# Padded input rows, a mean square summed ahead of TensorE, and w_out's low parts behind the last maxima

## The chip, the cores and the metric

One Trainium2 chip, all 8 of its cores. The time is device microseconds of the slowest core. The kernel has two inputs of 512 tokens; four cores work on each, a core on 128 of its tokens, and each computes what it needs of the keys and values by itself.

## What is computed

One encoder layer and a last RMSNorm, in float32. Cut to what matters:

```python
h = rms_norm(x, norm_attn_g)
proj = h @ w_in                      # 1024 x 2304
ya = global attention, 8 heads of 64, 2 key heads, rope, 512 keys
yb = neighbourhood attention, 8 heads of 64, 256 candidate keys a core, learned bias
y = concat([rms_norm(ya, out_norm_a_g), rms_norm(yb, out_norm_b_g)])
x = x + y @ w_out                    # 1024 x 1024
u = square(relu(rms_norm(x, norm_mlp_g) @ w_up))     # 1024 x 4096
x = x + u @ w_down                   # 4096 x 1024
out = rms_norm(x, final_norm_g)
```

## The kernel before

**Split operands.** Each float32 operand of a product is a high part (a cast to fp32r, by ScalarE) and a low part (value minus high part, by VectorE); a product is three matmuls (`three`, L533 to L535). The weights come in 96 pieces of 128 rows by 1024 columns (the first 8, with x, are narrower), numbered in the order of use: x with the key and value columns of group A (IN_KV, 8 pieces), w_in (IN_QA, IN_QK, IN_V), w_out (OUT, 8 pieces: OUT to OUT + 3 for group B, the rest for group A), then w_up and w_down in four chunks (UP, DOWN). Each engine runs its own list, written out by hand, and they meet at semaphores only. ScalarE's `split(n)` (L866 for w_out, with the row gain of the output norm in it, L868 for the others) waits for the landing of piece n and for TensorE's having used piece n - 8 (`w_used`), and casts it. VectorE's `split(n)` (L1081 for w_out, L1084 for the others) waits for that and writes the low part. TensorE's `wait_piece(n)` waits for the low parts up to n (`lo_ready`), so both lists must take the pieces in one order. SyncE issues all transfers in order of the pieces; each waits until its slot's last piece has been used, and the 8 late slots wait until the first piece of w_out has been.

**x's pieces.** `xkv` holds, on each row of the model's width, 512 tokens' values, 256 columns of w_in and the gain: X_ROW = 769 floats, one row behind the other, 3076 bytes each. 8 transfers take 128 rows each (L488), and the first ScalarE and VectorE work (`x_hi`, `x_lo`) and the first projection go with them.

**Attention.** Sixteen heads ("units") in 8 pairs, group B first. TensorE's `scores(i)` makes a pair's scores; VectorE's `row_maxes(i)` takes two maxima (L1211 for B, L1204 for A), ScalarE's `exponents(i)` the two exponentials (L943, L947); TensorE's `turn_probs(b)` (L634) turns block b of the probabilities into a bank, `keep_turned(b)` copies it out (ScalarE the even blocks, L959, VectorE the odd ones, L1224), and `values_b`, `values_a` (L646, L660) multiply by the values. Two banks take the turned blocks, so block b waits for the copy of block b - 2. `invert_sums` and `widen_inverses` (VectorE), `scale_rows` (TensorE, L671), `keep_scale` (ScalarE, L963) and `scale_y` (VectorE, L1242) divide by the row sums. ScalarE's `yT_high` (L977) and VectorE's `yT_low` (L1248) split y, which stands already turned.

**The output product.** The norm of y is applied behind it: y is multiplied unscaled, and each group's product gets its own factor when it is added to x1. For the factor `square_y` squares y (ScalarE, L967), `mean_square` (TensorE, L678) multiplies the four 128-column blocks of the squares by a column of ones in four accumulating products, and `root_y` (ScalarE, L972) and a reciprocal (VectorE, L1287, L1295) finish it. TensorE does out_b(0) and (1), mean_square(B), out_b(2) and (3), mean_square(A), then group A's 4 pieces for the left half and for the right half. VectorE adds B's product to x1 in two halves (L1292) and A's in four quarters (`finish_x1`, L1307). `turn_x1` (TensorE, L779) turns a quarter of x1, `x1T_high` (ScalarE, L1020) and `x1T_low` (VectorE, L1314) split it, and the up product (`up`) needs these parts. TensorE turns the first two quarters behind pieces 1 and 2 of the right half, the others behind the first pieces of the up product. VectorE's list from here is:

```python
finish_x1(0)
split(UP[0] + 1)
x1T_low(0)
x1T_low(1)
finish_x1(1)
splits(UP[0] + 2, UP[0] + 4)
x1T_low(2)
x1T_low(3)
```

and then the other pieces of w_up and w_down in order, among them two waits for the sum behind each chunk's relu.

Of the kernel before, what the change touches and what calls it, by code (L numbers as in the profile page):

```python
# [57 lines left out]
X_ROW = SEQ + KV + 1  # L58
IN_KV = 0
# [130 lines left out]
def x_rows_layout(tokens, w_in, gain):  # L190

    return np.concatenate([tokens.T, w_in[:, QA_COLS:A_COLS], gain[:, None]], 1)
# [16 lines left out]
def encoder_program(nc, xkv_in, x_in, w_in, bias_c, final_gain, w_out, w_up, w_down, tables_c,  # L209
                    ident_c, y_out):  # L210
    with ExitStack() as ctx:
# [87 lines left out]
        linv = sb("linv", [P, UNITS])  # L299
        y_rms = sb("y_rms", [P, 2])  # L300
# [58 lines left out]
        y_sq_ready = sem("y_sq_ready")  # L359
        yT_hi_ready = sem("yT_hi_ready")  # L360
# [40 lines left out]
        def piece(n):  # L401

            if n < IN_QA:
                return xkv_in[n * P:(n + 1) * P, :]
# [125 lines left out]
        def _(pe):  # L530
# [143 lines left out]
            def mean_square(g):  # L674

                pe.wait_ge(y_sq_ready, g + 1)
                for i in range(4):
                    mm = nc.tensor.matmul(ps[Y_STAT_BANKS[g]][:, 0:1], square[:, g, tok(i)], ones[:, 0:1],  # L678
                                          start=(i == 0), stop=(i == 3))
                mm.then_inc(y_ms_ready, 1)  # L680
# [86 lines left out]
            mean_square(GRP_B)  # L767
            out_b(2)
            out_b(3)
            mean_square(GRP_A)  # L770
# [12 lines left out]
            for h in range(HALVES):  # L783
                for j in range(4):
# [7 lines left out]
                    if h == 1 and j in (1, 2):  # L792
                        turn_x1(j - 1)
# [64 lines left out]
        def _(act):  # L858
# [106 lines left out]
            def square_y(g):  # L965
                act.wait_ge(y_written, g + 1)
                nc.scalar.activation(square[:, g, :], y[:, half_cols(1 - g)], ACT.Square).then_inc(y_sq_ready, 1)  # L967
# [26 lines left out]
            split(OUT + 3)  # L994
            exponents(5)
            keep_turned(4)
            split(OUT + 4)
# [3 lines left out]
            split(OUT + 5)  # L1001
            exponents(7)
            keep_turned(8)
            yT_high(GRP_B)
            keep_turned(10)
            split(OUT + 6)
            keep_scale(GRP_A)
            square_y(GRP_B)
            yT_high(GRP_A)
            split(OUT + 7)  # L1010
            square_y(GRP_A)
            root_y(GRP_B)
            splits(UP[0], UP[0] + 2)
            root_y(GRP_A)
            splits(UP[0] + 2, UP[0] + 4)
# [60 lines left out]
        def _(dve):  # L1076
# [167 lines left out]

            def yT_low(g):
# [8 lines left out]
            splits(OUT, OUT + 2)  # L1254
# [12 lines left out]
            split(OUT + 2)  # L1267
            keep_turned(5)
            row_maxes(6)
            split(OUT + 3)  # L1270
# [3 lines left out]
            split(OUT + 4)  # L1274
            keep_turned(9)
            invert_sums(GRP_A)
            widen_inverses(GRP_A)
            keep_turned(11)
            yT_low(GRP_B)
            split(OUT + 5)  # L1280
            scale_y(GRP_A)
            yT_low(GRP_A)
# [166 lines left out]
```

## Time and profile before

| | |
|---|---|
| time, median of 3 runs | 194.64 us (194.6 to 194.72) |
| the profiled execution's own time | 193.95 us |
| its span, slowest core (core 3) | 192.1 us; the cores 191.0 to 192.1 |
| mean granted TensorE clock, by core | 0.990 to 0.999 |
| TensorE busy, share of the span | 180.9 us, 94% |
| VectorE | 155.1 us, 81% |
| ScalarE | 147.5 us, 77% |
| GpSimd | 5.2 us, 3% |
| read from HBM | 51.85 MB, 273 GB/s over the span |

The span goes from the first to the last instruction on a core; the profiled execution's own time has 1.85 us around it. The profile counts engine work, not waits and issues. PE is TensorE, PEld its weight loads, DVE VectorE, ACT ScalarE, POOL GpSimd, SPq the queue of SyncE. In a row of an engine in time order stand the start, the time from the first to the last, the line, the operation, what is written and read, how often, and in brackets the idle time just before with what ended it. Operations overlap at their ends: the next one starts some 0.1 us before the last is over. Each fp32 product with a column of ones, and each transpose, is one or two records; four products of a mean square are x8.

### The profile page before, as it was taken

The numbers are of one execution on the slowest core, as the hardware profiler recorded it, in microseconds if no ns is written. First come the engines' busy times: TensorE is split into PE (matmuls) and PEld (weight loads), VectorE is DVE, ScalarE is ACT, GpSimd is POOL, SyncE is SP. The second block draws the span as 40 slices with busy tenths as digits, with TensorE's granted clock in tenths as the row PEclk, the third lists the DMA queues.
The fourth block names the chain that finished last, engine by engine and source line by source line (L and its number), as shares of the span: only waits on it lengthen the run. The fifth ranks groups of instructions, "written<-read, shape, count | busy, mean of one in ns | idle before, by whom it ended". The sixth has DMA issues, their size and how long they took to land.

```text
span 192.1 us, 2763 instructions; the slowest of 8 cores (191.0 to 192.1 us)
## 1 busy us (share of the span) xinstructions
PE 180.9 (94%) x996; PEld 147.0 (77%) x996; DVE 155.1 (81%) x207; ACT 147.5 (77%) x225; POOL 5.2 (3%) x10
## 2 busy tenths in 40 slices
PE   7699789999999999999999999999999999999980
PEld 7689448788868667788878888888888888888880
DVE  0478984699798799865899999999969999599521
ACT  5599465996959899696479999998799778996112
POOL 0000001300000000000000000000000000000130
PEclk9999999999999999999999999999999999999996
DMA  6899999999999799639999999999999999960003
GB/s 162 254 311 311 318 310 333 319 312 349 325 324 346 234 289 300 230 56 262 288 321 356 270 346 322 349 339 327 290 334 366 354 306 324 321 270 2 3 0 109
DMA packets 16158, 52.56 MB, mean 274 GB/s; under 512 B 1680, under 2 KB 2064, under 8 KB 16144
## 3 DMA queue, kind: packets, MB, share of 16 engines
q1 hardware_dynamic: 16144, 52.38, 84.7%
q8 instruction: 8, 0.13, 0.3%
q14 instruction: 6, 0.05, 0.1%
HBM read 51.85 MB, written 0.52 MB: 273 GB/s over the span
## 4 chain that ended last, share of the span: by engine, by line
PE 75%; DMA 9%; DVE 7%; ACT 3%; SPq 3%; issue 2%; ACTq 0%
PE ps L533 20%; PE ps L535 19%; PE ps L534 19%; DMA w_raw<-w_in 9%; PE ps L573 5%; SPq L488 3%; PE ps L577 3%; PE ps L802 2%; DVE negmax L1204 2%; PE ps L634 1%; DVE w_lo L1081 1%; DVE turned L1224 1%; ACT w_hi L868 1%; DVE w_lo L1084 1%; PE ps L602 1%
## 5 line engine op out<-in xcount | busy, mean ns | idle before, releaser
L1084 DVE TENSOR_TENSOR w_lo<-w_raw,w_hi 128x1024 fp32r<-128x1024 f32 (+1 forms) x58 | 62.5, 1109 | 7.5 <-ACT w_hi L868 6.7
L868 ACT CAST w_hi<-w_raw 128x1024 fp32r<-128x1024 f32 (+1 forms) x58 | 54.1, 965 | 7.9 <-DMA w_raw<-w_in 4.4
L1084 DVE TENSOR_TENSOR late_lo<-late_raw,w_hi 128x1024 fp32r<-128x1024 f32 x24 | 27.9, 1217 | 4.3 <-ACT w_hi L868 4.2
L533 PE MATMUL ps<-w_hi,uT_hi 128*128 128x512 f32 (+1 forms) x72 | 26.7, 371 | 0.0
L535 PE MATMUL ps<-w_hi,uT_lo 128*128 128x512 f32 (+1 forms) x72 | 26.4, 367 | 0.0
L868 ACT CAST w_hi<-late_raw 128x1024 fp32r<-128x1024 f32 x24 | 24.2, 1058 | 2.7 <-PE ps L535 2.7
L533 PE MATMUL ps<-w_hi,x1T_hi 128*128 128x512 f32 x64 | 25.4, 396 | 0.0
L535 PE MATMUL ps<-w_hi,x1T_lo 128*128 128x512 f32 x64 | 25.0, 390 | 0.0
L534 PE MATMUL ps<-w_lo,x1T_hi 128*128 128x512 f32 x42 | 16.4, 390 | 0.0
L534 PE MATMUL ps<-late_lo,uT_hi 128*128 128x512 f32 (+1 forms) x44 | 15.9, 362 | 0.0
L535 PEld LDWEIGHTS ps<-w_hi,uT_lo 128*128 128x128 f32 x72 | 13.5, 188 | 2.4
L533 PEld LDWEIGHTS ps<-w_hi,uT_hi 128*128 128x128 f32 x72 | 13.5, 188 | 2.3
L533 PEld LDWEIGHTS ps<-w_hi,x1T_hi 128*128 128x128 f32 x64 | 12.0, 188 | 2.8 <-DVE w_lo L1084 0.4
L535 PEld LDWEIGHTS ps<-w_hi,x1T_lo 128*128 128x128 f32 x64 | 12.0, 188 | 2.6
L1099 DVE SCALAR_TENSOR_TENSOR x_lo<-w_raw,x_hi 128x512 fp32r<-128x512 f32 x8 | 6.0, 751 | 9.1 <-ACT x_hi L883 9.1
L577 PE MATMUL ps<-w_lo,x_hi 128*128 128x512 f32 x32 | 10.4, 405 | 1.8 <-DVE w_lo L1084 1.7
L573 PE MATMUL ps<-w_hi,x_hi 128*128 128x512 f32 x32 | 10.3, 402 | 0.4 <-ACT w_hi L868 0.3
L534 PE MATMUL ps<-w_lo,uT_hi 128*128 128x512 f32 (+1 forms) x28 | 10.5, 374 | 0.0
L1081 DVE SCALAR_TENSOR_TENSOR w_lo<-w_raw,tables,w_hi 128x1024 fp32r<-128x1024 f32 x8 | 10.1, 1277 | 0.0
L573 PE MATMUL ps<-w_hi,x_lo 128*128 128x512 f32 x32 | 9.9, 391 | 0.0
L577 PEld LDWEIGHTS ps<-w_lo,x_hi 128*128 128x128 f32 x32 | 5.9, 188 | 4.8 <-DVE w_lo L1084 3.7
L534 PEld LDWEIGHTS ps<-late_lo,uT_hi 128*128 128x128 f32 x44 | 8.3, 188 | 1.4
(151 smaller groups left out, 334.3 us busy)
## 6 DMA issues: line engine op xcount, KB each, us to landing
w_raw<-w_up SPq DMA_DIRECT2D x21, 512.0 KB, 15.3
late_raw<-w_down SPq DMA_DIRECT2D x19, 512.0 KB, 14.2
w_raw<-w_in SPq DMA_DIRECT2D x16, 512.0 KB, 16.9
w_raw<-w_down SPq DMA_DIRECT2D x13, 512.0 KB, 16.1
w_raw<-w_out SPq DMA_DIRECT2D x8, 512.0 KB, 16.8
w_raw<-xkv SPq DMA_DIRECT2D x8, 384.5 KB, 8.9
early_raw<-w_up SPq DMA_DIRECT2D x6, 512.0 KB, 12.2
late_raw<-w_up SPq DMA_DIRECT2D x5, 512.0 KB, 10.3
```

The lines of the kernel that those rows point to most:

```text
L488: sp.dma_start(dst, src).then_inc(landed(n)[0], 16)
L533: nc.tensor.matmul(out, a_hi, b_hi, start=first, stop=False, skip_group_check=shared)
L534: nc.tensor.matmul(out, a_hi, b_lo, start=False, stop=False, skip_group_check=shared)
L535: return nc.tensor.matmul(out, a_lo, b_hi, start=False, stop=last, skip_group_check=shared)
L573: nc.tensor.matmul(ps[bank][:, :], x[:, k, tok(t)], hi(n)[:, c0:c0 + BANK], start=first and x is x_hi, stop=False)
L577: mm = nc.tensor.matmul(ps[bank][:, :], x_hi[:, k, tok(t)], lo(n)[:, c0:c0 + BANK], start=False, stop=last)
L802: mm = nc.tensor.transpose(ps[UT_BANKS[h]][:, j * P:(j + 1) * P], u[:, c % 2, (4 * h + j) * P:(4 * h + j + 1) * P], ident[:, :])
L868: ins = nc.scalar.copy(hi(n), raw(n))
L1081: ins = nc.vector.scalar_tensor_tensor(lo(n), raw(n), out_row_gain(n), hi(n).bitcast(F32), ALU.mult, ALU.subtract)
L1084: ins = nc.vector.tensor_tensor(lo(n), raw(n), hi(n).bitcast(F32), ALU.subtract)
L1099: nc.vector.scalar_tensor_tensor(x_lo[:, k, :], x_raw(k), x_gain(k), x_hi[:, k, :].bitcast(F32), ALU.mult, ALU.subtract).then_inc(x_lo_rea ...
L1204: nc.vector.reduce_max(negmax[:, unit:unit + 1], s[:, :], AX_X, negate=True).then_inc(max_ready, 1)
```

## The change

Three parts. The rows of `xkv` get a pitch of 832 floats (3328 bytes); the transfers still take their first 769 floats. `square_y` writes the squares so that the four blocks' values of a token stand side by side, VectorE sums them (`sum_squares`, new), and TensorE's mean square is one product. And the casts and low parts of w_out take other places in the lists of ScalarE and VectorE; with them the mean squares, the squares, the roots, UP[0] to UP[0] + 3 and the first two `turn_x1` move.

```diff
 KV = 2 * KVH * HD
 CHUNKS = FF // D
 X_ROW = SEQ + KV + 1
+X_PITCH = 832
 IN_KV = 0
 IN_QA = IN_KV + DT
 QA_PIECES = DT // 2
...
 def x_rows_layout(tokens, w_in, gain):
-    return np.concatenate([tokens.T, w_in[:, QA_COLS:A_COLS], gain[:, None]], 1)
+    rows = np.zeros((D, X_PITCH), np.float32)
+    rows[:, :X_ROW] = np.concatenate([tokens.T, w_in[:, QA_COLS:A_COLS], gain[:, None]], 1)
+    return rows
 def bias_layout(q, table):
...
         def piece(n):
             if n < IN_QA:
-                return xkv_in[n * P:(n + 1) * P, :]
+                return xkv_in[n * P:(n + 1) * P, 0:X_ROW]
             if n < IN_QK:
                 k = 2 * (n - IN_QA)
                 return w_in[k * P:(k + 2) * P, 0:QA_COLS].rearrange("(k p) c -> p k c", p=P)
...
             def mean_square(g):
-                pe.wait_ge(y_sq_ready, g + 1)
-                for i in range(4):
-                    mm = nc.tensor.matmul(ps[Y_STAT_BANKS[g]][:, 0:1], square[:, g, tok(i)], ones[:, 0:1],
-                                          start=(i == 0), stop=(i == 3))
-                mm.then_inc(y_ms_ready, 1)
+                pe.wait_ge(y_sum_ready, g + 1)
+                nc.tensor.matmul(ps[Y_STAT_BANKS[g]][:, 0:1], y_sum[:, g, :], ones[:, 0:1], start=True,
+                                 stop=True).then_inc(y_ms_ready, 1)
             pe.wait_ge(x_rms_ready, 1)
...
             values_a(3)
             out_b(0)
             out_b(1)
-            mean_square(GRP_B)
             out_b(2)
             out_b(3)
+            mean_square(GRP_B)
             mean_square(GRP_A)
             def turn_x1(i):
...
                         mm.then_inc(w_used, 1)
                     elif j == 3:
                         mm.then_inc(out_half, 1)
-                    if h == 1 and j in (1, 2):
-                        turn_x1(j - 1)
+                    if h == 1 and j >= 2:
+                        turn_x1(j - 2)
             def turn_u(c):
...
             def square_y(g):
                 act.wait_ge(y_written, g + 1)
-                nc.scalar.activation(square[:, g, :], y[:, half_cols(1 - g)], ACT.Square).then_inc(y_sq_ready, 1)
+                nc.scalar.activation(square[:, g, :].rearrange("p (q j) -> p j q", j=4),
+                                     y[:, half_cols(1 - g)].rearrange("p (j q) -> p j q", j=4),
+                                     ACT.Square).then_inc(y_sq_ready, 1)
             def root_y(g):
...
             exponents(3)
             keep_turned(2)
             exponents(4)
-            split(OUT + 3)
             exponents(5)
             keep_turned(4)
-            split(OUT + 4)
             keep_scale(GRP_B)
             exponents(6)
             keep_turned(6)
-            split(OUT + 5)
             exponents(7)
             keep_turned(8)
+            split(OUT + 3)
             yT_high(GRP_B)
             keep_turned(10)
-            split(OUT + 6)
+            split(OUT + 4)
             keep_scale(GRP_A)
+            split(OUT + 5)
+            yT_high(GRP_A)
             square_y(GRP_B)
-            yT_high(GRP_A)
-            split(OUT + 7)
             square_y(GRP_A)
+            splits(OUT + 6, OUT + 8)
             root_y(GRP_B)
-            splits(UP[0], UP[0] + 2)
             root_y(GRP_A)
-            splits(UP[0] + 2, UP[0] + 4)
+            splits(UP[0], UP[0] + 4)
             def x1T_high(i):
                 act.wait_ge(x1_turned, i + 1)
...
                 nc.vector.tensor_tensor(y[:, half_cols(1 - g)], ps[Y_BANKS[g]][:, :], square[:, 2 + g, :],
                                         ALU.mult).then_inc(y_written, 1)
+            def sum_squares(g):
+
+                dve.wait_ge(y_sq_ready, g + 1)
+                nc.vector.reduce_sum(y_sum[:, g, :], square[:, g, :].rearrange("p (q j) -> p q j", j=4), AX_X).then_inc(
+                    y_sum_ready, 1)
+
             def yT_low(g):
                 cols = slice(4 * (1 - g), 4 * (2 - g))
                 dve.wait_ge(yT_hi_ready, g + 1)
...
             row_maxes(0)
             row_maxes(1)
             row_maxes(2)
-            splits(OUT, OUT + 2)
+            split(OUT)
             prep_low(PREP_QA, flat(qT_lo[:, :, :]), flat(qT_hi[:, :, :]))
             prep_low(PREP_KA, kT_lo[:, :], kT_hi[:, :])
             keep_turned(1)
...
             keep_turned(3)
             widen_inverses(GRP_B)
             row_maxes(5)
-            split(OUT + 2)
+            split(OUT + 1)
             keep_turned(5)
             row_maxes(6)
-            split(OUT + 3)
             row_maxes(7)
             keep_turned(7)
             scale_y(GRP_B)
-            split(OUT + 4)
             keep_turned(9)
             invert_sums(GRP_A)
             widen_inverses(GRP_A)
+            split(OUT + 2)
             keep_turned(11)
             yT_low(GRP_B)
+            split(OUT + 3)
+            scale_y(GRP_A)
+            split(OUT + 4)
+            yT_low(GRP_A)
             split(OUT + 5)
-            scale_y(GRP_A)
-            yT_low(GRP_A)
+            sum_squares(GRP_B)
+            sum_squares(GRP_A)
             splits(OUT + 6, OUT + 8)
             split(UP[0])

```

Left out are the lines that declare the tile `y_sum` (128 x 2 x 128 float32) and the semaphore `y_sum_ready`.

## Rows read from the trace of the kernel before

**Rows 1.** busy by stage: PE, PEld, DVE, ACT, POOL; granted clock, DMA share, GB/s
```profile
5.00:10.00 5.00, 3.58 (x26) 3.26 (x27) 2.45 (x5) 2.95 (x6) 0.00 (x0) 1.00 0.90 262
10.00:15.00 5.00, 4.85 (x37) 4.34 (x37) 3.73 (x8) 4.53 (x10) 0.00 (x0) 1.00 1.00 314
170.00:175.00 5.00, 5.00 (x23) 4.09 (x22) 5.00 (x7) 4.41 (x6) 0.00 (x0) 1.00 0.25 102
```

**Rows 2.** ScalarE in time order: start, us, line, operation, shapes, [idle <-releaser]
```profile
23.58 1.05 ACT L868 CAST w_hi<-w_raw 128x1024 fp32r<-128x1024 f32 x1 [1.87 <-DMA w_raw<-w_in]
```

**Rows 3.** chain that ended last, in time order: start, us, what
```profile
72.21 0.95 issue
...
75.63 1.19 DVE w_lo L1081
```

**Rows 4.** TensorE in time order, 72 to 101 us
```profile
72.04 1.09 PE L634 MATMUL ps<-ident,probs 128*128 128x128 f32 x8
...
73.06 1.09 PE L660 MATMUL ps<-turned,pj 128*64 128x128 f32 x16
...
74.08 0.65 PE L634 MATMUL ps<-ident,probs 128*128 128x128 f32 x4
...
75.74 1.09 PE L660 MATMUL ps<-turned,pj 128*64 128x128 f32 x16
...
76.77 0.65 PE L634 MATMUL ps<-ident,probs 128*128 128x128 f32 x4
...
78.13 1.09 PE L660 MATMUL ps<-turned,pj 128*64 128x128 f32 x16
...
83.62 0.95 PE L678 MATMUL ps<-ones,square 128*128 128x1 f32 x8
...
84.43 0.49 PE L533 MATMUL ps<-w_hi,yT_hi 128*128 128x512 f32 x1
...
88.10 0.49 PE L533 MATMUL ps<-w_hi,yT_hi 128*128 128x512 f32 x1
...
94.17 0.39 PE L533 MATMUL ps<-w_hi,x1T_hi 128*128 128x512 f32 x1
...
100.21 0.50 PE L533 MATMUL ps<-w_hi,x1T_hi 128*128 128x512 f32 x1
```

**Rows 5.** VectorE in time order, a sum and 76 to 99 us
```profile
37.10 1.21 DVE L1117 TENSOR_REDUCE hss<-rt 128x16 f32<-128x1024 f32 x1
...
76.75 0.68 DVE L1224 COPY turned<-ps 128x512 f32<-128x512 f32 x1
...
78.24 0.69 DVE L1224 COPY turned<-ps 128x512 f32<-128x512 f32 x1 [0.24 <-PE ps L634]
...
80.91 0.69 DVE L1242 TENSOR_TENSOR y<-ps,square 128x512 f32<-128x512 f32 x1 [0.19 <-PE ps L660]
...
82.90 2.48 DVE L1081 SCALAR_TENSOR_TENSOR w_lo<-w_raw,tables,w_hi 128x1024 fp32r<-128x1024 f32 x2
...
86.37 1.22 DVE L1084 TENSOR_TENSOR w_lo<-w_raw,w_hi 128x1024 fp32r<-128x1024 f32 x1 [1.00 <-ACT w_hi L868]
...
91.22 0.88 DVE L1307 SCALAR_TENSOR_TENSOR x<-ps,y_rstd,x 128x256 f32<-128x256 f32 x2 [1.94 <-issue]
...
98.94 1.22 DVE L1084 TENSOR_TENSOR w_lo<-w_raw,w_hi 128x1024 fp32r<-128x1024 f32 x1
```

**Rows 6.** ScalarE in time order, 81 to 87 us
```profile
81.63 0.62 ACT L977 CAST yT_hi<-y 128x512 fp32r<-128x512 f32 x1 [0.67 <-DVE y L1242]
...
82.16 1.15 ACT L866 ACTIVATE w_hi<-w_raw,tables 128x1024 fp32r<-128x1024 f32 x1
...
85.30 1.98 ACT L868 CAST w_hi<-w_raw 128x1024 fp32r<-128x1024 f32 x2
```

**Rows 7.** who waited for whom: us in total, times, longest
```profile
DVE x1T_lo L1314 <- ACT x1T_hi L1020: 0.5, 2, 0.3
```

**Rows 8.** the tile w_raw from 80 us on: ns min/median/max, first and last start
```profile
L868 ACT CAST w_hi<-w_raw x34: 1035/1056/1084, 85.3 to 175.5; 128x1024 fp32r<-128x1024 f32 x34
```

More of the change, by code:

```diff
@@ L299, in encoder_program @@
         linv = sb("linv", [P, UNITS])
+        y_sum = sb("y_sum", [P, 2, P])
         y_rms = sb("y_rms", [P, 2])
@@ L359, in encoder_program @@
         y_sq_ready = sem("y_sq_ready")
+        y_sum_ready = sem("y_sum_ready")
         yT_hi_ready = sem("yT_hi_ready")
```

## The prediction

> **What bounds the kernel now.** I read the busy times by stage first, then the chain of work that ended last in order of time, then each engine's own order of instructions from 72 to 100 us. By stage [rows 1] TensorE is held back only at the start, where it is busy 3.58 of 5 us; late in the span it is busy all of it, at a granted clock of 1.00, the level of 2.4 GHz. The start goes by the transfers: ScalarE's cast of a w_in piece at 23.58 had waited 1.87 us for its landing [rows 2], and everything behind it follows. The one other place where the chain leaves TensorE for long is the end of attention. There [rows 3] it stands on VectorE: 0.95 us at 72.21 in which the maxima of the last pair could have begun and the engine was still making w_out's low part OUT + 3, and then a whole low part (OUT + 4, 1.19 us) ahead of the copy of block 9. So two things pay in full: earlier transfers at the start, and less work either on TensorE or in front of VectorE's copies, as long as VectorE then keeps up.
>
> **The x rows.** 8 transfers of 128 rows of 3076 bytes, 3.15 MB. Bytes and count stay; only the place of a row in HBM moves. In 5 to 10 us, x alone, the engines move 262 GB/s at a share of 0.90, or 291 per full share; in 10 to 15, mostly w_in, 314 at 1.00 [rows 1]. Bound from above: if the x rows reached 314, 3.15 MB would take 10.0 instead of 10.8 us, 0.8 us saved, and the w_in piece behind them (1.87 us of waiting) passes that on. Bound from below: nothing, for the missing 7% may be the start of the chip's cores rather than the rows' place, since the share itself is short of 1 there. A loss has no mechanism that rows show: w_in's rows are also pieces of longer rows, and move at 314. I take 0.2 us, near the lower end, because the row of 5 to 10 us mixes both causes. The Trainium skill ("DMA: Bandwidth & Descriptors", How a descriptor splits into AXI transactions) has it that a descriptor that does not start at a multiple of 256 B begins its first transaction at the boundary below and fetches the bytes before the start for nothing. By it rows at 3076 r waste 126 B on average, some 4% of a row, an estimate of 0.4 us over this stretch; the trace of before, with rows at one pitch only, can't separate it.
>
> **w_out's low parts and casts, until the output product.** VectorE makes OUT alone ahead of the query and key low parts; OUT + 1 takes the place that OUT + 2 had. The gap left behind OUT is no gain: the low parts of q and k wait for ScalarE's high parts, which come when they came. From 72.21 the maxima of pair 7 start 0.95 us earlier, so the copy of block 7 is ready at about 74.1 instead of 75.0, and OUT + 4 no longer stands ahead of the copy of block 9. ScalarE loses the casts OUT + 3, 4 and 5 between its exponentials, so the probabilities are not later than now. TensorE's worth is read from its own starts [rows 4]: 8 transposes run in 73.06 - 72.04 = 1.02 us when nothing is waited for; blocks 8 and 9 took 75.74 - 74.08 = 1.66 and blocks 10 and 11 took 78.13 - 76.77 = 1.36. Both at 1.02 is 0.64 + 0.34 = 0.98 us. That is where w_out's first product starts, and no low part is missing there: OUT and OUT + 1 are long done.
>
> **The mean squares.** 4 products with the ones column take 84.43 - 83.62 = 0.81 us, twice [rows 4]. One product instead is a quarter, 0.20: 2 x 0.61 = 1.22 us less on TensorE. With the 0.98 TensorE alone would be 2.2 us ahead at the up product (94.17 to 92.0) and at its fifth piece (100.21 to 98.0).
>
> **What VectorE makes of it.** It pays for this: 2 sums, and the low parts OUT + 2 to OUT + 5 behind the last maxima. A sum over 1024 elements took 1.21 us [rows 5], so 512 elements cost 0.6; bounds 0.6 and, were the fourfold stride of the squares or the 128 results dear, 1.2. I take 0.6, as that row too reads short groups and writes many results. In order [rows 5]: the copy of block 9 can start when its transposes are done, 74.08 + 1.02 and a tenth, 75.2 instead of 76.75. From it to scale_y of group A it was 80.91 - 76.75 = 4.16, with 0.24 + 0.19 idle, so 3.73 of work; one low part more stands there now (OUT + 2 and 3 for OUT + 5), 2.48 / 2 with the overlap 1.20. That is 4.93, so 80.1; TensorE's values come at 80.91 - 0.98 = 79.9, so VectorE sets it. Then 0.6 for y, 1.2 for OUT + 4, 0.6 for yT_lo, 1.2 for OUT + 5, 1.2 for the sums, 2.4 for OUT + 6 and 7: 87.3. From UP[0]'s low part at 86.37 to the readiness for finish_x1(0) (91.22 less its 1.94 of idle) it is 2.91: 90.2, or 90.3 with a tenth for the waits between. So the 1.94 us of idle time is used up, and x1's last addition starts 0.9 us earlier, not 2.2. From there to UP[0] + 4's low part it was 98.94 - 91.22 = 7.72, of which 0.5 was waiting for x1T's high parts [rows 7]; with x1 later than TensorE now, and ScalarE free, that waiting goes: 97.6, which is 1.35 earlier. TensorE's fifth up piece starts just behind this low part now (100.21 against 98.94 + 1.14), and so it will at about 98.8: 1.4 us earlier, with 0.8 of TensorE's 2.2 lost in front of turn_x1 and of the first x1T low part.
>
> **ScalarE beside it** [rows 6]. yT_high of group A was at 81.63 and UP[0]'s cast at 85.30, 3.67 later. Behind a y at 80.1 the first is at 80.8; a square and a cast more (0.6 and 1.1) stand in between, so 86.2, and the cast's 1.0 ends at 87.2, as VectorE arrives at 87.3. Group A's root stands ahead of that cast now; its mean square ends where the output products of A begin, 88.10 - 2.2 = 85.9 [rows 4], while the table load, which is in those 3.67, still runs. The moved turn_x1 costs nothing of its own, as x1's first quarter comes only half of 0.88 after 90.3, near 90.8, and TensorE passes the place where it stood before that.
>
> **The transfers behind.** The w_out pieces are used no later than now, so no slot comes free later. At the end the share falls to 0.25 in 170 to 175 us and the last cast starts at 175.5 [rows 1, 8]; a TensorE 1.4 us earlier still finds its pieces, also because the transfers that wait for the first w_out piece restart about 1 us earlier.
>
> **Sum.** -1.4 (attention, mean squares and VectorE's chain) - 0.2 (x rows) = -1.6 us. The profiled execution took 193.95 us (span 192.1 and 1.85 around it), so 192.35; the median of the runs shown is 0.69 above it, and with the same offset I predict 193.0 us, 0.8% faster.
>
> **Rivals.**
> (a) The x rows give most of their bound, 0.7 instead of 0.2 us: 192.5. For it, the 291 against 314; against it, the share of 0.90. The rule named above points this way, with 0.4 us. To this case I add the one in which TensorE's 2.2 us arrive whole, which asks for a VectorE that is 0.8 us quicker than its rows: 192.2. Together 0.17.
> (b) The waits at blocks 9 and 11 are only exchanged, for ScalarE's exponentials or its copies: attention gives nothing, y comes at 80.9, and VectorE's chain with it, so the gain is 1.4 - 0.8 = 0.6, and 0.2 for x: 193.85 in the median. Against it, ScalarE loses three casts there. 0.13.
> (c) Sums or strided squares at twice their price: a sum of 1.2 makes VectorE's chain 1.2 us longer, which leaves 0.2 and the 0.2 of x: 194.25. 0.13.
> (d) Slower: the same place, worse. VectorE has no slack between 80 and 98.8, so each microsecond there is one of the end. At 0.6 a sum the gain is 1.4; it is gone at 1.3 a sum, and with x's 0.2 kept the kernel is slower by over 0.2% from 1.6 a sum; at 2.0 it is 195.8. The rows of 512 elements on VectorE are at 0.68 and 0.69 [rows 5]. 0.07.
> My forecast has 0.50, with its own range of 192.6 to 193.5.
>
> **How the numbers follow.** 0.2%, 0.4 us, is about what a measurement of this kernel tells from no change. Faster (below 194.25): the forecast, (a), (b) and none of (c), with a little taken off for costs not seen: 0.79. Same: most of (c): 0.13. Slower: (d) and a corner: 0.08. The range reaches from (a) to the better half of (c): 192.2 to 194.4.
>
> **What would show it.** In the profile after: the 8 transposes of blocks 8 and 9, and of 10 and 11, each in 1.0 us; w_out's first product near 79.8 (less x's gain); each mean square at 0.2 us; each sum at 0.6 us; no idle time of VectorE before finish_x1(0), and instead TensorE waiting some tenths in front of turn_x1 and of the up product; the fifth up piece at 98.8; the first cast of a w_in piece that waits, now at 23.58, some 0.2 earlier. Wrong it would be by a sum far from 0.6, by VectorE idle in 80 to 98 us (then more is gained), or by a transfer awaited after 170 us.

## The result, and the profile after

| | before | after |
|---|---|---|
| time, median | 194.60 us (7 runs, 194.04 to 194.72 and one of 216.64) | 193.36 us (7 runs, 192.16 to 193.74) |
| ratio, 95% interval | 1 | 0.9923 [0.9901, 0.9945] |
| the profiled execution's own time | 193.95 us | 193.36 us |
| spans of the 8 cores | 191.0 to 192.1 us | 189.5 to 191.6 us |
| mean granted clock, by core | 0.990 to 0.999 | 0.992 to 0.999 |
| TensorE, VectorE, ScalarE busy | 180.9, 155.1, 147.5 us | 179.8, 156.2, 148.3 us |

Faster by 0.8%, 1.5 us by the ratio, in a range of 1.1 to 1.9; the two medians are 1.24 us apart. In a second comparison (e11 below) the same kernel was at 0.9908 [0.9886, 0.9929]. In single executions of several of the kernels below one or two pairs of cores ran at a lower clock (a mean of 0.81 to 0.90), and the comparisons leave them out; in e9 and e12 nearly every execution had lowered cores, so those two are read by core. The slowest core of the profile after is core 7. The line numbers are 3 to 5 higher than before for TensorE and ScalarE (L634 is now L639, L678 is L682), and up to 12 higher for VectorE (L1307 is L1319).

TensorE in time order, core 7 after, against [rows 4] (core 3, the slowest before):

```profile
72.41 1.09 PE L639 MATMUL ps<-ident,probs 128*128 128x128 f32 x8
...
74.46 1.09 PE L639 MATMUL ps<-ident,probs 128*128 128x128 f32 x8
...
76.50 1.09 PE L639 MATMUL ps<-ident,probs 128*128 128x128 f32 x8
...
80.16 0.50 PE L538 MATMUL ps<-w_hi,yT_hi 128*128 128x512 f32 x1
...
85.73 0.50 PE L682 MATMUL ps<-ones,y_sum 128*128 128x1 f32 x4
86.09 0.48 PE L538 MATMUL ps<-w_hi,yT_hi 128*128 128x512 f32 x1
...
91.79 0.44 PE L782 MATMUL ps<-ident,x 128*128 128x128 f32 x2 [0.68 <-DVE x L1319]
...
93.67 0.47 PE L538 MATMUL ps<-w_hi,x1T_hi 128*128 128x512 f32 x1 [0.53 <-DVE x1T_lo L1326]
...
99.72 0.49 PE L538 MATMUL ps<-w_hi,x1T_hi 128*128 128x512 f32 x1
```

The transposes of blocks 8 and 9 stand in one row of eight now, and those of 10 and 11 too, 1.02 us each to the next row: the waits at blocks 9 and 11 are gone. w_out's first product starts at 80.16. Both mean squares together take 86.09 - 85.73 = 0.36 us instead of 1.62. And then TensorE idles, 0.68 us in front of `turn_x1` and 0.53 in front of the up product, for VectorE both times. At the fifth up piece it is 99.72 against 100.21, though the transposes of blocks 6 and 7 start at 72.41 on this core, 0.37 us later than in [rows 4]: 0.86 us gained over that stretch.

VectorE in time order, the same core, against [rows 5]:

```profile
75.58 0.69 DVE L1227 COPY turned<-ps 128x512 f32<-128x512 f32 x1 [0.59 <-PE ps L639]
...
80.35 0.69 DVE L1245 TENSOR_TENSOR y<-ps,square 128x512 f32<-128x512 f32 x1
...
83.94 1.28 DVE L1251 TENSOR_REDUCE y_sum<-square 128x128 f32<-128x512 f32 x2
85.13 2.47 DVE L1084 SCALAR_TENSOR_TENSOR w_lo<-w_raw,tables,w_hi 128x1024 fp32r<-128x1024 f32 x2
88.30 1.23 DVE L1087 TENSOR_TENSOR w_lo<-w_raw,w_hi 128x1024 fp32r<-128x1024 f32 x1 [0.70 <-ACT w_hi L871]
...
91.25 0.88 DVE L1319 SCALAR_TENSOR_TENSOR x<-ps,y_rstd,x 128x256 f32<-128x256 f32 x2
...
98.45 1.22 DVE L1087 TENSOR_TENSOR w_lo<-w_raw,w_hi 128x1024 fp32r<-128x1024 f32 x1
```

The two sums take 85.13 - 83.94 = 1.19 us, 0.6 each. The 1.94 us of idle time before `finish_x1(0)` is gone, as forecast. But there is a new gap of 0.70 us, before UP[0]'s low part, and it waits for ScalarE. There, against [rows 6]:

```profile
81.07 0.62 ACT L982 CAST yT_hi<-y 128x512 fp32r<-128x512 f32 x1 [0.20 <-DVE y L1245]
81.60 2.07 ACT L970 ACTIVATE square<-y 128x512 f32<-128x512 f32 x2
83.46 2.15 ACT L869 ACTIVATE w_hi<-w_raw,tables 128x1024 fp32r<-128x1024 f32 x2
...
87.22 3.89 ACT L871 CAST w_hi<-w_raw 128x1024 fp32r<-128x1024 f32 x4
```

The two squares, which write every fourth value, take 83.46 - 81.60 = 1.86 us to the next operation, 0.93 each, where I had counted 0.6. The second root, now ahead of UP[0]'s cast, adds 0.1: the roots take 87.22 - 86.92 = 0.30 us to the cast, and one took 0.16 before (85.14 to 85.30). So UP[0]'s cast is done about 0.7 us after VectorE is ready for it.

The start, against [rows 1] and [rows 2]; first the busy times (columns as there), then ScalarE:

```profile
5.00:10.00 5.00, 4.24 (x19) 4.12 (x20) 2.19 (x5) 2.94 (x7) 0.00 (x0) 1.00 0.98 239
10.00:15.00 5.00, 5.00 (x44) 5.00 (x44) 4.29 (x8) 4.93 (x11) 0.00 (x0) 1.00 1.00 299
170.00:175.00 5.00, 5.00 (x24) 4.08 (x23) 5.00 (x6) 4.07 (x6) 0.00 (x0) 1.00 0.14 57
```

```profile
23.27 1.05 ACT L871 CAST w_hi<-w_raw 128x1024 fp32r<-128x1024 f32 x1 [0.50 <-DMA w_raw<-w_in]
```

The cast that had waited 1.87 us and started at 23.58 starts at 23.27 behind a wait of 0.50. The bytes per microsecond on core 7 are not more than before. One core says little about the start, though, since its marks scatter by a microsecond from core to core. So I read the same mark on all 8 cores of each profiled execution and took the mean. In the table stand the start of the eighth `x_hi` (ScalarE), of the first transposes of probabilities, of w_out's first product and of the first `turn_x1` (TensorE), and of the last instruction; the last two columns are differences. The marks, here and in the expectations below, count from 0.24 us ahead of the span's start; in the differences that falls out. The runs named e1 to e11 are those of the next section.

| kernel | 8th x piece | first transposes | w_out | turn_x1 | end | transposes to turn_x1 | transposes to end |
|---|---|---|---|---|---|---|---|
| before | 16.98 | 57.43 | 80.05 | 91.62 | 191.55 | 34.19 | 134.12 |
| after | 16.46 | 57.18 | 78.83 | 90.48 | 190.34 | 33.30 | 133.16 |
| after again (e11) | 15.94 | 56.55 | 78.20 | 89.84 | 189.79 | 33.29 | 133.24 |
| pitch 3328 alone (e1) | 16.14 | 56.59 | 79.21 | 90.78 | 190.53 | 34.19 | 133.94 |
| all but the pitch (e2) | 17.31 | 57.59 | 79.23 | 90.88 | 190.75 | 33.29 | 133.16 |
| plain squares (e3) | 16.28 | 56.71 | 78.36 | 90.02 | 189.97 | 33.31 | 133.26 |
| IN_V + 3 last (e4) | 16.11 | 56.52 | 78.16 | 89.81 | 189.78 | 33.29 | 133.26 |
| pitch 3136 (e5) | 16.01 | 56.54 | 79.16 | 90.73 | 190.71 | 34.19 | 134.17 |
| xkv longer, pitch 3076 (e6) | 16.73 | 57.34 | 79.96 | 91.53 | 191.50 | 34.19 | 134.16 |
| folded sums (e7) | 15.97 | 56.36 | 78.01 | 88.86 | 188.90 | 32.50 | 132.54 |
| e7 and e4 together (e8) | 16.09 | 56.47 | 78.11 | 88.97 | 188.99 | 32.50 | 132.52 |
| pitch 3104 (e10) | 15.90 | 56.07 | 78.70 | 90.27 | 190.17 | 34.20 | 134.10 |

The two differences hardly scatter, while the marks before them do by half a microsecond. By the differences the new order with its sums is worth 0.96 us (134.12 to 133.16), and by the first column the padded rows are worth the better part of a microsecond: 16.7 to 17.3 in the three kernels with rows at 3076 bytes, 15.9 to 16.5 in all the others.

Why the slowest core is core 7 in this execution shows on ScalarE between 47 and 55 us, here in time order:

```profile
48.85 0.58 ACT L928 CAST kbT_hi<-ps 128x512 fp32r<-128x512 f32 x1
51.72 1.05 ACT L871 CAST w_hi<-w_raw 128x1024 fp32r<-128x1024 f32 x1 [2.29 <-DMA w_raw<-w_in]
52.68 0.58 ACT L928 CAST kbT_hi<-ps 128x512 fp32r<-128x512 f32 x1
```

The cast of IN_V + 3 waited 2.29 us for its transfer, and the high part of the keys of pairs 2 and 3 (52.68) stood behind it in ScalarE's list. VectorE waited 2.11 us for this high part, with its maxima behind it, and TensorE idled 1.71 us for those before the third pair's scores:

```profile
53.29 0.69 DVE L1190 TENSOR_TENSOR kbT_lo<-ps,kbT_hi 128x512 fp32r<-128x512 f32 x1 [2.11 <-ACT kbT_hi L928]
57.95 0.38 PE L621 MATMUL ps<-kbT_hi,qbT_hi 64*128 64x256 f32 x2 [1.71 <-DVE negmax L1214]
```

### The profile page after: what moved, and what is told of

Same layout as the page of the kernel before. It is cut to its first block, busy times and chain, and to the rows that moved or that the text cites. A ratio compares the mean times of both kernels' runs of the same rounds, so it can differ in the third digit from the quotient of the medians.

```text
span 191.6 us, 2741 instructions; the slowest of 8 cores (189.5 to 191.6 us)
## 1 busy us (share of the span) xinstructions
PE 179.8 (94%) x984; PEld 147.3 (77%) x984; DVE 156.2 (82%) x209; ACT 148.3 (77%) x225; POOL 4.9 (3%) x10
## 4 chain that ended last, share of the span: by engine, by line
PE 60%; DMA 14%; DVE 11%; ACT 7%; SPq 4%; issue 2%; ACTq 0%; DVEq 0%
PE ps L538 16%; PE ps L540 16%; PE ps L539 16%; DMA w_raw<-w_out 9%; DMA w_raw<-xkv 5%; DVE w_lo L1087 4%; PE ps L639 3%; SPq L493 2%; PE ps L805 2%; SPq L510 2%; ACT w_hi L871 2%; ACT x_hi L886 1%; DVE x_sq L1098 1%; PE ps L651 1%; PE ps L621 1%
## 5 line engine op out<-in xcount | busy, mean ns | idle before, releaser
L539 PE MATMUL ps<-late_lo,uT_hi 128*128 128x512 f32 (+1 forms) x44 | 15.9, 362 | 0.0
L540 PEld LDWEIGHTS ps<-w_hi,uT_lo 128*128 128x128 f32 x72 | 13.5, 188 | 2.4
L538 PEld LDWEIGHTS ps<-w_hi,uT_hi 128*128 128x128 f32 x72 | 13.5, 188 | 2.3
L869 ACT ACTIVATE w_hi<-w_raw,tables 128x1024 fp32r<-128x1024 f32 x8 | 9.1, 1146 | 1.0 <-issue 0.7
## 6 DMA issues: line engine op xcount, KB each, us to landing
w_raw<-w_in SPq DMA_DIRECT2D x16, 512.0 KB, 16.5
```

The costliest lines, as they stand in the source:

```text
L538: nc.tensor.matmul(out, a_hi, b_hi, start=first, stop=False, skip_group_check=shared)
L539: nc.tensor.matmul(out, a_hi, b_lo, start=False, stop=False, skip_group_check=shared)
L540: return nc.tensor.matmul(out, a_lo, b_hi, start=False, stop=last, skip_group_check=shared)
L869: ins = nc.scalar.mul(hi(n), raw(n), out_row_gain(n))
```

## The experiments

All are compared with the kernel before on the same chip. The expectations are quoted as they stood before the run.

**e1, the pitch alone.** The kernel before with this edit:

```diff
+X_PITCH = 832
-    return np.concatenate([tokens.T, w_in[:, QA_COLS:A_COLS], gain[:, None]], 1)
+    rows = np.zeros((D, X_PITCH), np.float32)
+    rows[:, :X_ROW] = np.concatenate([...], 1)
+    return rows
-                return xkv_in[n * P:(n + 1) * P, :]
+                return xkv_in[n * P:(n + 1) * P, 0:X_ROW]
```

> The kernel before with rows of xkv at 3328 bytes, nothing else. After the whole change the eighth x piece was split 0.5 us earlier (mean over the 8 cores, 16.98 to 16.46) and the root of x's mean square 0.5 us earlier (31.01 to 30.49), but the piece IN_V + 3 landed 1.4 us later (48.8 to 50.2), and ScalarE waited for it on every core. Theory A, the pitch gives the 0.5 us and the rest of the chain passes some of it on: 0.2 to 0.5 us faster than before (194.1 to 194.4). Rival B, the pitch gives nothing and the early 0.5 us is chance between two executions: 194.6, and the x pieces as before. Rival C, the pitch speeds x's pieces but the transfers behind them are what counts by 50 us: x's pieces early, TensorE's first scores not.

Measured: 0.9957 [0.9936, 0.9977], 0.8 us. The eighth x piece 0.84 us earlier, the first transposes of probabilities 0.84 too, the stretch to `turn_x1` unchanged at 34.19. Theory A holds in kind, but the gain is above its range of 0.2 to 0.5 us; B and C fall.

**e2, all but the pitch.** The changed kernel with `X_PITCH = X_ROW`.

> The changed kernel with the rows of xkv at their old 3076 bytes. If the new order of w_out's parts and the summed mean square are what counts: 0.8 to 1.0 us faster than before (193.7). If most came from the pitch: within 0.4 us of before. In the profile the 16 transposes of blocks 8 to 11 run without a gap, and the fifth up piece comes 0.7 to 0.9 us earlier, measured from the first transposes of the probabilities.

Measured: 0.9955 [0.9938, 0.9972], 0.9 us, and 133.16 us from the transposes to the end, the same as with the pitch. The two parts are of one size, and they add up as far as the intervals tell: 0.9957 x 0.9955 = 0.9912, inside both intervals of the whole.

**e3, the stride on the reading side.** The changed kernel, ScalarE writing plain squares and VectorE reading them 128 values apart:

```diff
-                nc.scalar.activation(square[:, g, :].rearrange("p (q j) -> p j q", j=4),
-                                     y[:, half_cols(1 - g)].rearrange("p (j q) -> p j q", j=4),
-                                     ACT.Square).then_inc(y_sq_ready, 1)
+                nc.scalar.activation(square[:, g, :], y[:, half_cols(1 - g)], ACT.Square).then_inc(y_sq_ready, 1)
-    nc.vector.reduce_sum(y_sum[:, g, :], square[:, g, :].rearrange("p (q j) -> p q j", j=4), AX_X)
+    nc.vector.reduce_sum(y_sum[:, g, :], square[:, g, :].rearrange("p (j q) -> p q j", j=4), AX_X)
```

> The changed kernel with ScalarE's squares written in the plain order (as before) and VectorE's sum reading them at a stride of 128 values instead. In the changed kernel the two squares took 2.07 us where a plain one took 0.6 each, ScalarE reached UP[0]'s cast that much later, and VectorE idled 0.70 us in front of UP[0]'s low part. Theory: the stride on the writing side is the price; squares at 0.62 again, sums still at 0.6 each, VectorE's idle 0.70 us gone, and the kernel 0.7 us faster than the changed one (about 1.9 us faster than before, 192.7). Rival: the sum's strided reading costs VectorE what ScalarE saves (a sum of 1.0 us): no better than the changed kernel.

Measured: 0.9912 [0.9892, 0.9931], and 133.26 us from the transposes to the end against the changed kernel's 133.16: the rival. ScalarE and VectorE, core 1:

```profile
79.72 1.15 ACT L970 ACTIVATE square<-y 128x512 f32<-128x512 f32 x2
```

```profile
82.07 2.09 DVE L1249 TENSOR_REDUCE y_sum<-square 128x128 f32<-128x512 f32 x2
84.07 2.47 DVE L1082 SCALAR_TENSOR_TENSOR w_lo<-w_raw,tables,w_hi 128x1024 fp32r<-128x1024 f32 x2
86.46 1.22 DVE L1085 TENSOR_TENSOR w_lo<-w_raw,w_hi 128x1024 fp32r<-128x1024 f32 x1
```

ScalarE's squares are at 1.15 for both, and the gap before UP[0]'s low part is gone, but the sums take 84.07 - 82.07 = 2.00 us instead of 1.19. The stride costs 0.8 us for both groups on whichever engine has it, and both engines are on the path. The Trainium skill (SBUF — State Buffer, Specifications (TRN2)) gives this memory lines of 16 bytes, and says that each cross to a new line pays a penalty. Every fourth float is a new line each time, and so is one 128 floats on: the trace agrees on both engines. Other strides were not tried, so that it is the lines which set the price is not shown.

**e7, no stride at all.** The changed kernel with plain squares, and the sum by halves:

```diff
+            def fold_squares(g):
+                dve.wait_ge(y_sq_ready, g + 1)
+                nc.vector.tensor_tensor(square[:, g, 0:2 * P], square[:, g, 0:2 * P],
+                                        square[:, g, 2 * P:4 * P], ALU.add).then_inc(y_folded, 1)
             def sum_squares(g):
-                dve.wait_ge(y_sq_ready, g + 1)
-                nc.vector.reduce_sum(...)
+                dve.wait_ge(y_folded, g + 1)
+                nc.vector.tensor_tensor(y_sum[:, g, :], square[:, g, 0:P],
+                                        square[:, g, P:2 * P], ALU.add).then_inc(y_sum_ready, 1)
```

with both folds ahead of both sums in VectorE's list.

> The changed kernel with neither the strided squares nor the strided sum: ScalarE writes plain squares, and VectorE adds the upper half of each group's 512 columns to the lower one and the upper 128 of these to the lower ones (2 additions a group instead of a reduction). The stride cost ScalarE 0.8 us on two squares (2.07 against 1.15), or VectorE 0.8 us on two sums (2.09 against 1.28) when it read instead. Theory: the additions take 0.4 and 0.25 each, 1.2 us in all as the two sums now, VectorE's idle 0.7 us in front of UP[0]'s low part goes, and the stretch from the first transposes of probabilities to the end is 0.7 us shorter than the changed kernel's 133.2 us; 1.2% faster than before. Rival: VectorE's list is bound elsewhere, no gain, 0.9% faster than before.

Measured: 0.9856 [0.9835, 0.9877], 2.8 us faster than before; the stretch to the end 132.54 us, 0.62 shorter than the changed kernel's. VectorE, core 5:

```profile
82.19 0.75 DVE L1250 TENSOR_TENSOR square<-square 128x256 f32<-128x256 f32 x2
82.86 0.48 DVE L1256 TENSOR_TENSOR y_sum<-square 128x128 f32<-128x128 f32 x2
83.26 2.47 DVE L1083 SCALAR_TENSOR_TENSOR w_lo<-w_raw,tables,w_hi 128x1024 fp32r<-128x1024 f32 x2
85.76 1.23 DVE L1086 TENSOR_TENSOR w_lo<-w_raw,w_hi 128x1024 fp32r<-128x1024 f32 x1
```

Four additions take 83.26 - 82.19 = 1.07 us, no gap follows them, and TensorE's wait in front of `turn_x1` is gone, while the one in front of the up product stays:

```profile
91.12 0.47 PE L539 MATMUL ps<-w_hi,x1T_hi 128*128 128x512 f32 x1 [0.52 <-DVE x1T_lo L1333]
```

So VectorE's chain is still the bound there.

**e4 and e8, the cast of IN_V + 3 behind the keys.** The changed kernel (e4), and e7 (e8), with

```diff
                 prep_high(prep, kbT_hi[:, 2 * i:2 * i + 2, :].rearrange("p j k -> p (j k)"))
-                if i == 0:
-                    split(IN_V + 3)
+            split(IN_V + 3)
```

> The changed kernel with ScalarE's cast of the piece IN_V + 3 behind the last high part of the group B keys instead of in front of it. On the slowest core of the changed kernel this cast waited 2.29 us for its landing, with the keys' high part behind it, VectorE's low part behind that, and TensorE 1.71 us idle in front of the third pair's scores. Theory: a late landing of that one piece makes the slowest core, so its core falls in with the others (191.6 to 190.3) and the kernel gains 0.5 to 1.0 us over the changed one, 192.5 to 192.9. Rival: the piece is needed by the value products right behind anyway, so the wait only moves to TensorE: no gain.

> The changed kernel with the two additions a group instead of the strided squares and sum, and with ScalarE's cast of IN_V + 3 behind the last high part of the keys. If both remedies add up: 0.7 us from the first and 0.4 from the second over the changed kernel, 1.4 to 1.5% faster than before (191.1). If they don't, as the rest of the chain gives it back: no better than the second alone, 0.9895.

Measured: e4 0.9895 [0.9870, 0.9921], against 0.9908 [0.9886, 0.9929] and 0.9923 of the changed kernel: within the intervals. e8 0.9855 [0.9833, 0.9877] against e7's 0.9856: nothing added. Core 7 was the slowest, with 191.4 to 191.6 us, in four of the seven executions of the first comparison, and 190.4 at most in e11 with the clock kept, where the cast stood at its old place too: a late core comes and goes without this order being changed. The late transfer is seen on core 7 of the profile after, but that this order mends the time is not shown.

**e5, e6, e10, what in the pitch counts.** On the kernel before: pitch 784 floats (e5), 776 floats (e10), and the old pitch with 84 more rows behind the last (e6), which makes xkv as large as the padded one.

> The kernel before with rows of xkv at 784 floats, 3136 bytes: a multiple of 64 but not of 256. With 3328 bytes alone the eighth x piece was split at 16.1 instead of 17.0 us (mean over the cores), the first transposes of probabilities came 0.8 us earlier and the kernel was 0.4% faster. If what counts is that a row starts at a multiple of 256 bytes (the Trainium skill has a rule of that kind in DMA: Bandwidth & Descriptors, How a descriptor splits into AXI transactions), about a quarter of it is left: the eighth piece at 16.8, and no more than 0.1% faster. If what counts is a multiple of 64: all of it, 16.1 and 0.4% faster.

> The kernel before with 84 rows more behind the 1024 that are read: xkv is as large as with the padded rows, so that what lies behind it in HBM can move in the same way, and its own rows stay at 3076 bytes. If the rows' starts are the cause of the pitch's gain: as before, eighth x piece at 17.0 us, within 0.2%. Rival, the place of the other tensors is the cause: 0.4% faster, and the x pieces at 16.1.

> The kernel before with rows of xkv at 776 floats, 3104 bytes: a multiple of 32, not of 64. 784 floats (64 bytes) gave all that 832 gave: the eighth x piece at 16.0 us, 0.5% faster. If the boundary that counts is 64 bytes: half or less of it, the eighth piece at 16.5 to 17.0 us, 0 to 0.3% faster. If it is 32 bytes: all of it again, 16.0 us and 0.5%.

Measured: e5 0.9947 [0.9929, 0.9966], e10 0.9923 [0.9903, 0.9944], e6 0.9994 [0.9978, 1.0011]. The place of the other tensors is nothing; a row pitch that is a multiple of 32 bytes gives all that 3328 gives: in e5, e10 and e1 the eighth piece is at 15.9 to 16.1 us, against 16.7 to 17.3 in the three kernels at 3076. A boundary of 256 bytes, or of 64, is not it. The trace's records of single packets show where the gain arises. The median x packet takes 122 ns at either pitch, half of them have started at 8.5 us at either, and a core moves 242 GB/s over the first 16 us in both (means over the cores). But the last x packet starts at 16.3 us before and 15.1 in e1 (also means), and the first packet of the w_in pieces behind them at 11.6 and 12.6. So the list of transfers is worked off 4.7 us out of order before, and 2.5 in e1; it is 4.0 to 5.1 us in the three kernels at 3076 bytes, and 1.4 to 2.5 in e1, e5, e10 and the changed kernel. The records do not name the engine of a packet. I read the spread as some of the 16 engines lagging behind the others, so that less spread gives earlier pieces at the same bytes per microsecond; that is argued, not shown. Why they would lag when rows start at any multiple of 4 bytes is open, and multiples of 8 and 16 were not tried.

**e9, the mean squares as four products again.** The changed kernel, with plain squares, the sums left out and

```diff
-                pe.wait_ge(y_sum_ready, g + 1)
-                nc.tensor.matmul(ps[Y_STAT_BANKS[g]][:, 0:1], y_sum[:, g, :], ones[:, 0:1], start=True,
-                                 stop=True).then_inc(y_ms_ready, 1)
+                pe.wait_ge(y_sq_ready, g + 1)
+                for i in range(4):
+                    mm = nc.tensor.matmul(ps[Y_STAT_BANKS[g]][:, 0:1], square[:, g, tok(i)], ones[:, 0:1],
+                                          start=(i == 0), stop=(i == 3))
+                mm.then_inc(y_ms_ready, 1)
```

> The changed kernel with the mean square as it was, four products with the ones column on plain squares, at its new place behind the output products of B; no sum on VectorE. Padded rows and the new order of w_out's parts stay. TensorE loses the 1.26 us that the sums saved it, and wins back what it waited for VectorE's x1 (0.70 and 0.53 us in the changed kernel). Theory: VectorE's chain was the bound, so summing on it is worth next to nothing as written: within 0.2 us of the changed kernel, 0.8 to 0.9% faster than before, first transposes of probabilities to the end 133.2 us. Rival: TensorE's work counts: 1.2 us slower than the changed kernel, 0.2% faster than before.

Measured: 1.0618 [1.0592, 1.0645], 12 us slower, which neither theory had; this compares lowered clocks with the full one. TensorE, VectorE, then busy times by stretch with the granted clock as the third number from the end, core 1:

```profile
83.70 1.84 PE L683 MATMUL ps<-ones,square 128*128 128x1 f32 x16
85.41 0.49 PE L538 MATMUL ps<-w_hi,yT_hi 128*128 128x512 f32 x1
```

```profile
86.81 1.23 DVE L1087 TENSOR_TENSOR w_lo<-w_raw,w_hi 128x1024 fp32r<-128x1024 f32 x1 [2.42 <-ACT w_hi L873]
```

```profile
84.00:85.00 1.00, 1.00 (x11) 1.00 (x11) 0.39 (x1) 0.37 (x2) 0.00 (x0) 1.00 0.96 180
86.00:87.00 1.00, 1.00 (x6) 0.83 (x5) 0.18 (x1) 1.00 (x2) 0.00 (x0) 1.00 0.94 352
...
89.00:89.50 0.50, 0.50 (x4) 0.42 (x3) 0.50 (x1) 0.50 (x1) 0.00 (x0) 0.99 0.69 254
89.50:90.00 0.50, 0.50 (x4) 0.41 (x3) 0.46 (x3) 0.12 (x1) 0.00 (x0) 0.81 1.06 287
...
150.00:160.00 10.00, 10.00 (x43) 8.41 (x42) 9.27 (x9) 7.42 (x9) 0.00 (x0) 0.81 1.02 343
```

Both groups' products run back to back for 85.41 - 83.70 = 1.71 us, each on one column. Four microseconds later the granted clock falls from 1.00 (2.4 GHz) to 0.81, between the two levels of 2.4 and 1.2 GHz, and stays there until TensorE's work ends; the mean over the span is 0.889 to 0.894 on all 8 cores. The Trainium skill (TensorE: Matmul & The Clock Gate, Seeing it yourself) knows such a third level, 13/16, as a peak-current limit that takes a whole die. The 0.81 agrees. The whole die does not: in one of the six executions cores 0 and 1 stayed at 0.990 and 0.992 while 2 and 3 beside them were at 0.891 and 0.889.

Those two cores answer the question the run was meant for. Their spans are 190.2 us both; the changed kernel's eight cores in e11, at 0.992 to 0.998, took 189.1 to 190.4, 189.6 on average. With the clock kept the four products cost about 0.6 us more than the summed form. So the sum gives less than the 1.2 us that it saves on TensorE. That alone would rest on two cores of one execution, but all 8 cores of the profile bear it out up to `turn_x1`: it comes 33.94 us after the first transposes, 0.65 more than 33.29, and at most 0.3 of that is the fallen clock, which covers the last 0.2 to 1.4 us of the stretch. TensorE no longer waits there for VectorE, and VectorE waits 2.42 us for UP[0]'s cast, which stands behind the later roots. So neither theory is right: with the four products TensorE is the bound up to here, and the price lies between the two forecasts. The rest, 203.7 - 190.2 = 13.5 us on a core, goes with the clock. Of 48 spans of cores (six executions) 46 had a lowered clock in e9, and 4 of 48 in e11 on the same chip, so it is something in e9's kernel that brings it. The new order and the padded rows are in e11 too, and plain squares in e3, where none of six executions had a lowered core (on another chip). That leaves the four products in one piece and the missing sums of VectorE, which no run took apart. In the kernel before the same products ran in two stretches of 0.81 us, 3.7 us apart.

**e12, the additions on GpSimd.** e8 with the four additions in GpSimd's list.

> As the kernel with folded sums and the cast of IN_V + 3 last (0.9855), with the four additions given to GpSimd, which is idle there. VectorE's chain in front of x1 is 1.1 us shorter. Theory: VectorE is still the bound there (TensorE waits 0.53 us for the first x1T low part), so TensorE's remaining waits go and the stretch from the first transposes of probabilities to the end is 0.5 us shorter, 132.0 us; 0.983 of before. Rival: GpSimd is too slow for it (128x512 took it 2.3 us; four additions some 3 us, due in 3 us), so the mean squares come late and x1 with them: no gain or a loss of up to 1 us.

Measured: median 207.52 us, from 194.19 to 208.04, and 193.89 before. The profiled execution is the one at 194.19 us, with all 8 cores between 0.983 and 0.999. GpSimd, VectorE, TensorE and busy times, core 1:

```profile
80.20 2.81 POOL L1401 TENSOR_TENSOR square<-square 128x256 f32<-128x256 f32 x2 [47.76 <-ACT square L970]
82.97 2.82 POOL L1405 TENSOR_TENSOR y_sum<-square 128x128 f32<-128x128 f32 x2
```

```profile
80.64 4.84 DVE L1082 SCALAR_TENSOR_TENSOR w_lo<-w_raw,tables,w_hi 128x1024 fp32r<-128x1024 f32 x3
```

```profile
84.46 0.38 PE L683 MATMUL ps<-ones,y_sum 128*128 128x1 f32 x2 [0.68 <-POOL y_sum L1405]
85.85 0.56 PE L683 MATMUL ps<-ones,y_sum 128*128 128x1 f32 x2 [1.01 <-POOL y_sum L1405]
```

```profile
84.00:86.00 2.00, 0.53 (x3) 0.45 (x4) 1.49 (x2) 0.29 (x2) 1.80 (x2) 0.98 0.97 262
86.00:88.00 2.00, 2.00 (x6) 1.71 (x7) 0.32 (x1) 1.55 (x3) 0.00 (x0) 0.50 0.92 307
90.00:92.00 2.00, 2.00 (x11) 1.62 (x10) 1.80 (x5) 0.49 (x1) 0.00 (x0) 1.00 1.04 311
```

Each addition takes GpSimd about 1.4 us, whether 256 or 128 columns wide, where VectorE took 0.37 and 0.24. This is not its own speed: on the same core it multiplied 128 x 128 values in 0.47 us at 30.72, with VectorE idle. VectorE is slower beside it too, with 4.84 us for three low parts that take 3.67 in e9. So the two engines hold each other up here; through what, no run took apart. The mean squares wait 0.68 and 1.01 us, TensorE is busy 0.53 of 2 us, and the granted clock falls to 0.50 (1.2 GHz) in the next two, and is back at 1.00 (2.4 GHz) by 90 us. In the other seven executions two to six cores had a mean of 0.88 to 0.89 and spans of 203.8 to 206.3 us, while the rest took 190.4 to 193.0. Those undisturbed spans, and the 190.3 to 192.4 of the profiled execution, stand against 188.3 to 189.7 in e8's profile: the move to GpSimd costs 2 to 3 us of its own, and the rival holds with a greater loss than it had. The fall to 0.50 shows on four of the profile's cores only (1, 2, 4 and 7). They take 135.9 us from the first transposes to the end, and the other four, with the same waits for the sums, 134.4 to 134.7, where e8 has 132.5: 2 us are the late sums, and 1.2 to 1.5 more the clock. Why so many of its executions fall to 0.88 is open here too.

**e11, the changed kernel again.**

> The changed kernel once more, beside the others of this call. 0.9923 of before in its first comparison; the pitch alone gave 0.9957 and the rest alone 0.9955, which together would be 0.9912. Expected 0.991 to 0.993.

Measured: 0.9908 [0.9886, 0.9929].

## Why the prediction was right, and where its terms were off

The forecast was 193.0 us in 192.2 to 194.4, 0.8% faster; measured were 193.36 us and 0.8%. The mechanism of most steps is in the profile. Two terms of the sum were mis-sized, in opposite directions: the gain of the x rows, and that of VectorE's chain by the price of the strided squares.

- **The x rows, 0.2 us.** They gave 0.8 (e1: 0.84 us at the eighth piece, 0.43% of the time). This is about rival (a)'s figure. The bounds of 0 and 0.8 held, barely, but the reasoning for them did not: I took the gain to be a higher rate, 291 against 314 GB/s, and the rate of the start did not rise. The spread within the list of transfers shrank. The Trainium skill's account of split descriptors (DMA: Bandwidth & Descriptors, How a descriptor splits into AXI transactions) pointed the right way, that a row's start matters; its 256-byte boundary does not fit e5 and e10, which by that rule keep, by an estimate, 96 and 112 of 126 wasted bytes a row, and have all of the gain.
- **w_out's low parts until the output product, 0.98 us.** From the first transposes to w_out's first product it is 22.62 us before, 21.65 after and 21.64 in e2: 0.97. Both waits went, and rival (b) falls.
- **The mean squares, 1.22 us on TensorE.** 1.62 to 0.36, 1.26.
- **The sums, 0.6 each on VectorE.** 0.6 each.
- **The squares.** Here is the step that missed. I priced them at "a square ... (0.6)" and had ScalarE's cast of UP[0] end as VectorE arrives. The strided squares cost 0.93 each, VectorE idles 0.70 us, and the chain's gain is 0.96 us instead of 1.4. The lateness is rival (c) in kind, at 0.7 us where (c) had 1.2, and through ScalarE; the second root ahead of that cast (0.1) had no term at all. VectorE idle in 80 to 98 us was named as a sign that more would be gained; it was idle, and less was gained, as the work it waited for was late. e3 shows that the stride and not the engine has the price, e7 that without it 0.62 of it comes back.
- **TensorE waiting in front of turn_x1 and the up product.** Forecast as 0.8 us in all, found as 0.68 + 0.53 = 1.21.
- **The moved turn_x1, the transfers behind.** Nothing in the trace speaks against them: on core 7 no transfer is awaited after 56 us, and the share is 0.14 in 170 to 175 us.

So -1.6 was forecast; the parts measured alone make -0.8 and -0.9, -1.7. The median was 0.4 us above the forecast, less than the interval's width. The two wrong terms, +0.6 and -0.4 to -0.5, nearly cancelled: that the total came so close is luck, and a run of the whole kernel alone would have shown neither.

## What to carry to other kernels

Price an operation whose access pattern changes by a row with that pattern, and ask for each engine on the chain what a stride does: here it was 0.8 us wherever it was put, and adding halves did the same sum without it. Try the rows of an array at a pitch of a multiple of 32 bytes, even if the rate of the transfers shows nothing: what counted here was when a piece had landed whole. And read the granted clock of every core and execution before a large difference is put down to work: in e9 0.6 us of some 14 on a core were work.

## What the runs showed of the hardware

- The granted clock can go to 0.81 on a pair of cores and not on its neighbours, and in e9's profile it stays there until TensorE's work ends. Lowered cores were seen in 2 of 6 executions of the changed kernel in e11, in all 6 of e9, in 7 of 8 of e12, in none of 11 of the kernel before on that chip. What brings it is not settled.
- ScalarE squares 128 x 512 values in 0.5 to 0.6 us, and in 0.93 us when it writes every fourth value; VectorE sums them by fours in 0.6 us from neighbours and in 1.0 us from values 128 apart.
- With rows of 3076 bytes at a pitch of 3076 the first packet of the next pieces starts 4.7 us ahead of the last of these 3.15 MB, at 3328 bytes 2.5 us; the median packet is 122 ns in both.
- Beside VectorE's low parts GpSimd took 1.4 us for an addition of 128 columns as for 256, and three low parts took VectorE 4.84 us instead of 3.67.
